# A Conformer convolution and its norm spread over other phases, and eight modulation pieces moved beside the block inversion

## What was changed

`conformer` is gone. The Conformer's two halves are now the first eight blocks of the projections, and VectorE makes the gated unit and the taps before it convolves q, k and v; the small ba projection stands before the z blocks. The layer norm's sums, centring and scaling are in `between`, which has lost its two pieces. All eight pieces are in `delta_blocks`, with a ring of two buffers; their matmuls stand behind the blocks' matmuls, and loads three to eight behind the lane loads in the DMA issuer's order. There the gate rows are made with one wide matmul, and ScalarE applies the norm's last step. One weight buffer and the sums lie in the room of the tokens `K.X`, so `delta_states` loads x again. The diff, cut to its core:

```diff
-MIXER_LOADS = [(0, 512), (512, 512), (1024, 512), (OFF_Z, 512), (OFF_CF, 512), (OFF_CF + 512, 512), (OFF_BA, 16)]
+MIXER_LOADS = [(OFF_CF, 512), (OFF_CF + 512, 512), (0, 512), (512, 512), (1024, 512), (OFF_BA, 16), (OFF_Z, 512)]
...
 def mixer_inputs(K, I, C, zT, cfa, cfs, ba, W):
...
         @block.scalar
...
+            for m in range(N_CF):
+                act.wait_ge(S["mm_x"], m + 1)
+                dst, func = ((cfa, ACT.Copy), (cfs, ACT.Sigmoid))[m // NCF]
+                act.activation(dst[:, m % NCF, :], K.bank[2 * (m % 4)][:, :], func).then_inc(S["plain_out"], 1)
...
         @block.vector
         def _(dve):
+            glu = Chain(dve, S["glu"])
+            for m in range(NCF):
+                dve.wait_ge(S["plain_out"], NCF + m + 1)
+                y, z = cfa[:, m, :], cfs[:, m, :]
+                glu(dve.tensor_tensor(y, y, z, ALU.mult))
+                glu(dve.tensor_scalar(z, y, col("cf_dw_w", HALO * NCF + m), col("cf_dw_b", m), ALU.mult, ALU.add))
+                for d in range(-HALO, HALO + 1):
...
+                    glu(dve.scalar_tensor_tensor(out=z[:, lo:hi], in0=y[:, lo + d * GRID_W:hi + d * GRID_W], ...
             dve.wait_ge(S["pads"], 4)
...
-def between(K, I, vecs, C, Ktok, Vtok, ba, G):
+def between(K, I, C, Ktok, Vtok, ba, cfs, cfT, G):
...
-        M = Stream(K, S, buf, [(vecs[0], I["w_mod"][0], I["b_mod"][0], n) for n in (10, 11)], (4, 5), as_rows=(0, 1))
...
+            turn(0)
+            turn(1)
+            for m in range(NCF):
+                mm = pe.matmul(SUM1[:, :], K.ones, cfs[:, m, :], start=(m == 0), stop=(m == NCF - 1))
+            mm.then_inc(S["sum1"], 1)
...
+            for m in range(NCF):
+                pe.wait_ge(S["sq_cf"], m + 1)
+                mm = pe.matmul(SUM2[:, :], K.ones, cfT[:, m, :], start=(m == 0), stop=(m == NCF - 1))
+            mm.then_inc(S["sum2"], 1)
             pe.wait_ge(S["len_done"], len(sums_of))
             for n in range(JX + NT):
...
-            M.part(pe, 0)
-            M.part(pe, 1)
-            M.sum(pe, 0)
-            M.sum(pe, 1)
...
-                pe.matmul(K.bank[h][:, :], sel[:, 0, :], M.row[0:2, h * 512:(h + 1) * 512], start=True, stop=True)\
...
+            dve.wait_ge(S["sum1"], 1)
+            for m in range(NCF):
+                dve.scalar_tensor_tensor(out=cfs[:, m, :], in0=SUM1[:, :], scalar=-1.0 / CFC, in1=cfs[:, m, :], ...
+                turned(2 + m)
...
+            dve.wait_ge(S["rms_done"], 1)
+            dve.reciprocal(inv[:, :], rms[:, :]).then_inc(S["inv_cf"], 1)
+            dve.wait_ge(S["inv_cf"], 1)
+            for m in range(NCF):
+                dve.tensor_tensor(cfT[:, m, :], cfs[:, m, :], inv[:, :], ALU.mult).then_inc(S["normed"], 1)
...
-def conformer(K, I, vecs, cfa, cfs, cfT):
...
 def delta_blocks(K, I, vecs, C, G, O, St, LT, IT, QE, cfT, lane_in, lane_out):
...
+        place = {"mod_row": K.X[:, 4, :], "mod_sums": K.X[:, 5, :].rearrange("p (a n) -> p a n", a=2)}
+        M = Stream(K, S, lambda name, shape: place[name],
+                   [(vecs[0], I["w_mod"][0], I["b_mod"][0], n) for n in (4, 5, 10, 11, 6, 7, 8, 9)], (0, 0),
+                   [K.X[:, 0:4, :].rearrange("p j n -> p (j n)").rearrange("p (k n) -> p k n", k=KD),
+                    buf("mod_ring", [P, KD, WCH])[:, :, :]], spread=True)
+        GATES = 4
...
         def _(sp):
+            M.load_bias(sp)
+            for n in range(M.R):
+                M.load(sp, n)
             for n, (j, d) in enumerate(units):
...
                 sp.dma_start(lin[:, d], lanes_of(lane_in)[d * LANES:(d + 1) * LANES].rearrange("l (s t) -> l s t", t=RC))\
                     .then_inc(lane_ld[d], 16)
+            for n in range(M.R, M.N):
+                M.load(sp, n)
             sp.wait_ge(S["diag_set"], 2)
...
+            for n, name in ((2 * NT, "lt_out"), (2 * JX, "it_out"), (2 * NT, "be_out"), (2 * JX, "e_out"), (2 * NT, "gap_in")):
+                pe.wait_ge(S[name], n)
+            M.part(pe, 0)
+            for n in range(M.N):
+                if n + 1 < M.N:
+                    M.part(pe, n + 1)
+                if n < GATES:
+                    M.wide(pe, n, K.bank[1 + 2 * n])
+                else:
+                    M.columns(pe, n, K.bank[2], n - GATES)
...
+            for m in range(NCF):
+                act.activation(cfT[:, m, :], cfT[:, m, :], ACT.Silu, bias=..., scale=...).then_inc(S["cf_out"], 1)
...
+            dve.wait_ge(S["m_sum"], M.N)
+            columns_out(dve, K.bank[2], K.colA[:, WHERE_A["g_ffn"]:WHERE_A["g_ffn"] + KD],
+                        K.mods[:, 1, 1, :, :], K.mods[:, 1, 0, :, :], S["c_out"])
...
 def delta_states(K, x, Ktok, Vtok, G, O, St, LT, IT, QE, lane_out):
...
+                if i == 1:
+                    sp.dma_start(K.X[:, JC:NT, :], x.rearrange("(j p) n -> p j n", p=P)).then_inc(S["x_in"], 16)
```

More of the change, by code:

```diff
@@ L262, in add_bias_of @@
         pool.wait_ge(self.S["m_evac"], c + 1)
-        own = self.sums[0:2, c % 2, :]
-        pool.tensor_tensor(own, own, self.row[0:2, c * WCH:(c + 1) * WCH], ALU.add).then_inc(self.S["m_added"], 1)
+        if self.spread and c:
+            pool.wait_ge(self.S["m_added"], c)
+        g, bias = self.bias_at(c)
+        own = self.sums[g:g + 2, c % 2, :]
+        pool.tensor_tensor(own, own, bias, ALU.add).then_inc(self.S["m_added"], 1)
     def add_bias(self, pool):
@@ L585, in _, with left, turned_ba @@
         def _(pe):
-            for f in range(NQKV + n_plain):
-                n, m = divmod(f, 4)
+            def left(f):
+                if f < N_CF:
+                    pe.wait_ge(S["plain_out"], f + 1)
+                elif f < F_BA:
+                    pe.wait_ge(S["qkv_out"], f - N_CF + 1)
+                elif f == F_BA:
+                    pe.wait_ge(S["plain_out"], N_CF + 2)
+                else:
+                    pe.wait_ge(S["plain_out"], N_CF + 2 + f - F_BA)
+            def turned_ba():
+                pe.wait_ge(S["plain_out"], N_CF + 2)
+                pe.transpose(K.bank[1][:, 0:P], baT[:, 0:P], K.ident[:, :])
+                tr = pe.transpose(K.bank[1][:, P:P + 2 * RC], baT[0:2 * RC, P:2 * P], K.ident[0:2 * RC, 0:2 * RC])
+                tr.then_inc(S["ba_turned"], 1)
+            for f in range(F_END):
+                n, m = (divmod(f, 4) if f < F_BA else (F_BA // 4, 0) if f == F_BA else (F_BA // 4 + 1, f - F_BA - 1))
                 if m == 0:
@@ L590, in _ @@
                 if f >= 4:
[L592 to L596, removed]
+                    left(f - 4)
+                if f == F_BA:
+                    pe.wait_ge(S["qkv_out"], F_BA - N_CF - 3)
+                    for k in range(KD):
+                        tiles = K.hT[:, k, :].rearrange("p (j t) -> p j t", t=P)
+                        for g in range(4):
+                            mm = pe.matmul(K.bank[0][g * RC:(g + 1) * RC, 0:P * len(range(g, NT, 4))]
+                                           .rearrange("p (j t) -> p j t", t=P), K.wring[:, n % RING, k, 0:RC],
+                                           tiles[:, g::4, :], start=(k == 0), stop=(k == KD - 1))
+                    mm.then_inc(S["mm_x"], 1)
+                    continue
+                if f == F_BA + 2:
+                    turned_ba()
+                if N_CF <= f < F_BA and with_ctx(f - N_CF):
                     for k in range(KD):
@@ L604, in _ @@
                 mm.then_inc(S["mm_x"], 1)
[L605 to L618, removed]
         @block.gpsimd
@@ L648, in _ @@
                     silu(f - 2)
+            act.wait_ge(S["mm_x"], F_BA + 1)
+            act.activation(baT[:, 0:P], K.bank[0][:, 0:P], ACT.Copy).then_inc(S["plain_out"], 1)
+            act.activation(baT[0:2 * RC, P:2 * P], K.bank[0][0:2 * RC, P:2 * P], ACT.Copy).then_inc(S["plain_out"], 1)
             for f in range(NQKV - 2, NQKV):
                 silu(f)
[L651 to L659, removed]
+            for q in range(H1):
+                b = F_BA + 1 + q
+                act.wait_ge(S["mm_x"], b + 1)
+                act.activation(zT[:, q, :], K.bank[2 * (b % 4)][:, :], ACT.Silu).then_inc(S["plain_out"], 1)
         @block.vector
         def _(dve):
+            glu = Chain(dve, S["glu"])
+            col = lambda name, n: K.colA[:, WHERE_A[name] + n:WHERE_A[name] + n + 1]
+            for m in range(NCF):
[4 more added lines that the diff above has]
+                for d in range(-HALO, HALO + 1):
+                    if d == 0:
+                        continue
+                    lo, hi = max(0, -d) * GRID_W, (ROWS - max(0, d)) * GRID_W
+                    glu(dve.scalar_tensor_tensor(out=z[:, lo:hi], in0=y[:, lo + d * GRID_W:hi + d * GRID_W],
+                                                 scalar=col("cf_dw_w", (HALO + d) * NCF + m), in1=z[:, lo:hi],
+                                                 op0=ALU.mult, op1=ALU.add))
             dve.wait_ge(S["pads"], 4)
@@ L716, in _, with turn @@
```

(147 more changed lines are left out.)

178 lines of the change are left out of this document (39 added, 139 removed).

## The computation

```python
sh1, sc1, gt1, sh2, sc2, gt2 = jnp.split((jax.nn.silu(c) @ w_mod[l] + b_mod[l])[:, None, :], 6, axis=-1)

def conformer_module(cf_in, conv_fn, dw_w, dw_b, ln_g, ln_b):
    y = cf_in[..., :CF_CH] * jax.nn.sigmoid(cf_in[..., CF_CH:])
    y = conv_fn(y, dw_w) + dw_b                      # 15 taps, 64 tokens apart
    return jax.nn.silu(layernorm(y, ln_g, ln_b))

qkv_x, z_x, ba_x, cf_x = split_mixer_inputs(modulate(rmsnorm(x, g_mix[l]), sh1, sc1) @ w_in[l])
o_x, _, _ = bidir_gated_delta(*delta_inputs(qkv_x, ba_x, ...), s_fwd, s_bwd)
heads_x = jnp.concatenate([gated_head_norm(o_x, z_x, dn_norm_g[l]),
    conformer_module(cf_x, depthwise_conv_grid_columns, cf_dw_w[l], ...)], axis=-1)
x = x + gt1 * (heads_x @ w_out[l])
```

## Where the time went without the edit

| | before |
|---|---|
| time, median of 3 runs | 2809.68 us (2801.62 to 2812.18) |
| the profiled execution | 2796.37 us, its span 2794.6 us |
| TensorE (PE) busy | 2421.5 us, 87% |
| VectorE (DVE) busy | 1335.6 us, 48% |
| ScalarE (ACT) busy | 701.1 us, 25% |
| GpSimd (POOL) busy | 486.9 us, 17% |
| mean granted clock of TensorE | 0.942 |

### Profiler output for the unedited kernel

The page is one execution under the profiler, slowest core; times in us unless marked ns, Lnnn a source line. Parts: engine busy times, 40 slices in busy tenths (PEclk is TensorE's granted clock), DMA queues, the critical chain, the costliest instruction groups (busy, mean ns, idle before and its releaser), DMA issues. The chain is left out here.

```text
span 2794.6 us, 45254 instructions
## 1 busy us (share of the span) xinstructions
PE 2421.5 (87%) x17974; PEld 1410.5 (50%) x17974; DVE 1335.6 (48%) x2665; ACT 701.1 (25%) x1268; POOL 486.9 (17%) x473
## 2 busy tenths in 40 slices
PE   5997728987999999896489999979999699999988
PEld 2542428834444444342245566448877346455553
DVE  2633384524511111111788895966666561234442
ACT  3111521102111111111326541133333113044441
POOL 0000133201111111111000000033232230045550
PEclk9998778998999999998699999999999799999999
DMA  7103311017799999995706555244554832021001
GB/s 288 61 31 126 116 23 22 8 56 268 296 398 376 403 414 403 401 377 207 259 23 181 144 149 183 113 138 130 135 162 117 312 144 100 13 40 20 10 31 68
DMA packets 329094, 471.22 MB, mean 169 GB/s; under 512 B 151513, under 2 KB 225155, under 8 KB 304181
## 3 DMA queue, kind: packets, MB, share of 16 engines
q1 hardware_dynamic: 302821, 373.92, 38.7%
q10 hardware_dynamic: 12960, 69.21, 6.1%
q0 software_dynamic: 13104, 25.19, 2.4%
HBM read 413.82 MB, written 76.55 MB: 175 GB/s over the span
## 5 line engine op out<-in xcount | busy, mean ns | idle before, releaser
L2046 PE MATMUL psum<-ex_w,hT 128*64 128x512 f32 (+1 forms) x1104 | 326.3, 611 | 28.6 <-DMA ex_w<-in_exp_w_up 26.9
L2046 PEld LDWEIGHTS psum<-ex_w,hT 128*64 128x64 f32 (+1 forms) x1104 | 124.3, 157 | 224.5 <-issue 222.5
L4223 POOL TENSOR_SCALAR mla_pool<-mla_pool,at_stats 128x768 f32<-128x768 f32 x64 | 140.4, 2206 | 265.1 <-DVE at_stats L4241 265.1
L2278 DVE COPY slot_act_t<-psum 128x256 f32<-128x256 f32 x45 | 19.1, 425 | 325.0 <-PE psum L2054 325.0
L602 PE MATMUL psum<-hT,weights 128*128 128x512 f32 x384 | 168.5, 598 | 5.3 <-PEq L63 5.3
L2062 PE MATMUL psum<-ex_w,slot_act_t 128*64 128x512 f32 (+1 forms) x552 | 163.4, 597 | 1.4 <-DVE slot_act_t L2278 1.4
L2031 POOL DMA_INDIRECT scratch_ys<-slot_out,slot_row x45 | 45.4, 1009 | 465.2 <-issue 401.5
L602 PEld LDWEIGHTS psum<-hT,weights 128*128 128x128 f32 x384 | 73.7, 192 | 94.7 <-issue 94.3
L2234 ACT ACTIVATE slot_silu<-psum 128x256 f32<-128x256 f32 x45 | 17.3, 385 | 397.0 <-PE psum L2046 397.0
L3416 PE MATMUL psum<-rs_r_ident,rs_k_ident 64*64 64x96 f32 x1536 | 85.5, 251 | 16.9 <-POOL rs_k_ident L3388 14.6
L4121 PE MATMUL psum<-mla_kT,at_qT 128*128 128x512 f32 (+1 forms) x256 | 93.3, 489 | 2.6 <-DVE at_qT L4233 1.6
(11 more groups left out here) (629 smaller groups left out, 4632.8 us busy)
## 6 DMA issues: line engine op xcount, KB each, us to landing
ex_w<-in_exp_w_gate SPq DMA_DIRECT2D x64, 1024.0 KB, 8.9
ex_w<-in_exp_w_up SPq DMA_DIRECT2D x64, 1024.0 KB, 18.7
ex_w<-in_exp_w_down ACTq DMA_DIRECT2D x60, 1024.0 KB, 10.2
scratch_features<-tokens SPq DMA_DIRECT2D x96, 256.0 KB, 3.7
mod_ring<-in_w_mod SPq DMA_DIRECT2D x8, 2048.0 KB, 13.7
weights<-in_w_in SPq DMA_DIRECT2D x6, 2048.0 KB, 11.8
ex_w<-in_mod_w SPq DMA_DIRECT2D x6, 2048.0 KB, 12.5
ex_w<-scratch_ys SPq DMA_DIRECT2D x8, 1536.0 KB, 18.8
```

The costliest lines, as they stand in the source:

```text
L2046: mm = pe.matmul(bank[at:at + n, :], XT[:, k, at:at + n], W[:, 0:2, k * DE:(k + 1) * DE], start=(k == 0), stop=(k == KD - 1))
L4223: pool.tensor_scalar(Pm[:, q % 2, u, :], Pm[:, q % 2, u, :], st[:, 3, u:u + 1], None, ALU.mult)\
```

## Timing with the edit

Run time went down by 1.8%.

| | before | after |
|---|---|---|
| median of 4 runs each | 2809.22 us (2801.62 to 2812.18) | 2758.57 us (2756.27 to 2759.66) |
| recorded execution | 2796.37 us | 2758.68 us |
| TensorE, VectorE, GpSimd busy | 2421.5, 1335.6, 486.9 us | 2424.4, 1337.4, 504.5 us |

The ratio of the medians is 0.9823, 95% interval 0.9802 to 0.9843. The kernel is 1.8% faster, clear of the noise. TensorE's and VectorE's busy times hardly moved: the work is the same, and what the change took out is waiting.

What follows compares the result with a forecast made beforehand. It took the projections as TensorE-bound and the Conformer phase as set by VectorE's taps and norm; -55.3 - 1 + 0 + 4 = -52 us gave 2758 us, range 2743 to 2773.

Steps and rivals of the forecast that it cites:

- The phase taken away: Conformer phase between the projections' last matmul and the gate phase's first: its removal saves 55.3 us.
- the shorter end of the projections: End of the projections: the small projection no longer closes the phase, -1 us.
- The taps under the projections: Four blocks need some 37 us of VectorE, which is free there before the q blocks: nothing added.
- the phase was set by taps and norm, with the pieces under them: Conformer phase of 55.3 us: set by VectorE's taps (31.6 us) and the norm, with the modulation pieces under that.
- The gate phase: 37 us before; loses some 14 us of TensorE, gains two sums, a 3.35 us reciprocal, eight passes: 0, give or take 3.
- The tail of the pieces: Eight pieces before the block inverses arrive: a tail of 7 us that sticks out by 4 us, so +4.
- the size of the gap: TensorE's gap before the block inverses arrive, taken as 55.0 us, into which the eight pieces go.
- the forecast's own 52 us: Eight pieces with a ring of two and late loads: about 45 us for the stream and a tail of 7.
- the sum: All terms for the changed stretch together: -55.3 - 1 + 0 + 4 = -52 us.
- the way in which it was to end slower: Taps hold up evictions and pieces follow the inversion: 2809.7 - 55 + 82 = 2837 us; chance of slower 0.02.
- the first half: Slower case, in the projections: the taps hold up the TensorE evictions, +37 us.
- the second (the pieces come after the inversion, +45 us): Slower case, at the inversion: the pieces come after it instead of under it, +45 us.

Runs made afterwards that it cites:

- the second comparison: The unaltered changed kernel run once more beside the unaltered kernel before: 2759.09 us against 2803.36 us, ratio 0.9851 (0.9831 to 0.9871).

## Looking back

### Why the prediction was right in its time and wrong in two of its terms

The main cause of the gain is that a phase of 55.3 us is gone, which two chains filled side by side: VectorE's taps with the norm behind them (252.8 to 305.0 us), and the stream of modulation pieces (up to 303.3 us). The change moved both, to places where VectorE and TensorE had been waiting. The first matmul behind that phase starts 54.9 us earlier (252.10 instead of 306.98 us). Moving taps and norm was not enough: with all eight pieces left in a phase of their own the kernel took 2801.85 us beside 2802.71 us of before, no gain at all. That moving the pieces would not have been enough either is read from the trace, where VectorE is busy through the phase; it was not run.

- The phase taken away was put at -55.3 us and the shorter end of the projections at -1; the trace shows -54.9. The taps under the projections cost nothing, as forecast: TensorE was busy 94.63 of 95.00 us there, 94.62 before.
- That the phase was set by taps and norm, with the pieces under them, holds in the trace by under 2 us (305.0 against 303.3 us), and so it was only half of it. All eight pieces alone hold a phase of 59.6 us (the six that stood there by estimate 48.6 us), so the gain hung on a place for them as much as on the taps.
- The gate phase was put at 0, give or take 3, and came out 6.8 us shorter (37.06 to 30.31). What left was some 14 us at its end, the two pieces and their row matmuls. What came in was added in full to that in the prediction; but TensorE ends its part of the gate chain 22.2 us after the phase's start, and did so after 21.8 us before, so the norm's two sums lay in waits, and only the reciprocal (3.35 us) and the four passes behind it (2.5 us) with the small gate products ran past it.
- The tail of the pieces was put at +4 us and measured +23.9 (from the last block product to the first matmul on the inverses 74.2 us instead of 50.3). This is the step that failed, in three parts. The first was not foreseen: GpSimd's bias add was held for 18.7 us while VectorE inverted. With the bias added by TensorE instead, the kernel took 2751.11 us beside 2759.09, so this is 8 us. The second is the size of the gap. Its 55.0 us run from TensorE's last block matmul to the arrival of the inverses, but the pieces could start only 4.7 us into it, behind VectorE's last block product, and have to end before the phase does: before, the inverses' fetch was issued 45.4 us after the last block product. By that the forecast's own 52 us (45 for the stream and 7 behind it) would have stuck out by 6.6 us; the prediction doesn't say how it came to 4. The third is the pace of the stream: with the bias on TensorE the stream and its tail took 62.8 us to that fetch and not 52, some 3.5 us of it the added bias matmuls. A piece came every 6.7 us with two buffers, and every 5.5 with three in a phase of its own, the DMA engines being busy 0.85 and 0.99 of the time. That argues for the ring of two as the reason, but a third buffer beside the inversion was not run.
- With these terms the sum is -37.8 us, not -52, and still the time of 2758.57 us is the forecast's. The rows came from an execution of 2796.37 us, the sum was taken off a median of 2809.7, and the two differ by 13 us: the terms were 14 us too good, the base 13 us too high. In executions since, the kernel before took 2791.2 to 2809.5 us, and the second comparison gives a gain of 44.3 us. Part of this spread lay in the phase that is gone: a second recording of the kernel before spent 3.6 us more there, with its sums' matmuls at 5.66 us instead of 3.68. So the right time rested on errors that cancelled.
- Of the way in which it was to end slower, the first half (taps that hold up TensorE's evictions, +37 us) did not happen. Of the second (the pieces come after the inversion, +45 us) about half did, the +23.9 above: VectorE's last inversion work ends at 361.5 us, the stream's last sum at 385.5.

What stays open: why the phases behind the change, which are the same in all these kernels but for one load of x, took 2360.8 to 2369.5 us in the eight recorded executions, and whether a third buffer would take the rest of the tail; it wasn't tried.

### What to carry to other kernels

A phase that two chains fill is shortened only when both find another place, so before pricing its removal ask of each chain how long it would hold the phase alone. A gap is worth what lies between the moment when work can start in it and the moment by which it must end, not the idle time in front of the next matmul. And take a sum of trace rows off the time of the execution that was recorded, not off a median that differs from it.

### What the runs showed of the hardware

- GpSimd's add of 2 by 512 elements (1.26 us alone) was held for 18.7 us, and for 20.3 us in a second recording, by VectorE steps of 0.25 to 0.4 us with both inputs in SBUF that followed each other with no gap. In both recordings it got through at the same steps near the inversion's end, where two pairs took 1.45 to 1.48 us; such a pair took 0.39 us at the start. With a wait for the preceding step between them no add took over 1.48 us. The Trainium skill, page SBUF — State Buffer, sections Who interferes with whom and SBUF: two separate sides, says that a VectorE instruction with two SBUF inputs and a GpSimd instruction that reads SBUF share a read interface, and that whichever starts first has it for the whole instruction. The trace agrees on the contention; but here the loser waited for a long run of instructions and not for one, and there the measurement decides.
- It works the other way too, at a smaller price. In the kernel before, five such adds fell under taps two to four, which wait on each other, and these took 8.1, 9.0 and 9.0 us; in the changed kernel all four tap blocks took 7.26 us. That is some 0.9 us of VectorE for each add.
- A wait of VectorE for its own preceding step is dear for short steps: the inversion's 120 steps took 51.8 us with it and 31.7 us without it and without adds (323.74 to 355.42 us, with the bias on TensorE). With about 1 us taken off for each of the six adds let in, that is some 0.12 us a step.
- The sixteen matmuls of a piece took between 1.92 us and 3.64 us, the two levels of TensorE's clock (2.4 and 1.2 GHz). In the Conformer phase of the kernel before, the longer ones (3.1 to 3.6 us) stood behind waits of 2.6 us and more for a transfer, those of 1.92 us behind waits under 1 us. That is no rule: with the pieces alone in a phase, one piece behind a wait of 2.44 us took 1.92 us, and one behind no wait 3.64 us. What is shown is that a phase in which TensorE waits for pieces can be some microseconds longer in one execution than in another (granted clock 1.00 or 0.60 in the same 11 us of the same kernel).
